# Attention values as the stationary operand, probabilities divided on ScalarE, x loaded by channel, and new engine orders in a hybrid decoder layer

## The chip, the cores and the metric

One core of a Trainium2 chip runs the whole kernel in one launch. The metric is device microseconds of one execution. Five engines work beside each other, each through its own list of instructions in order, and meet at semaphores: TensorE (PE, matrix products into the PSUM banks), VectorE (DVE), ScalarE (ACT), GpSimd (POOL) and SyncE (SP, which here only issues DMAs). Sixteen DMA engines serve the core.

## What is computed

One layer over 512 tokens of 1024 channels. A normed input goes through one projection; its columns feed a sliding-window attention (8 heads, 2 key heads, sinks and a relative bias) and a state-space part (SSD, 8 heads, chunks of 128). Both go through an output projection and are added to x. Then a mixer picks, for every token and each of 8 heads, 16 of 16384 experts by two small searches, and every expert is a row of a down table and a row of an up table. All numbers are float32.

```python
def layer(h):
    xn = rms_norm(h, norm_mix); proj = xn @ w_in          # q, k, v, z, xbc, dt
    p = exp(scores - m); denom = sum(p) + exp(sink - m)
    attn = (p / denom) @ v
    ssd = rms_norm((ssd_scan(silu(conv(xbc)), dt, ...) + d_skip * xs) * silu(z), ssd_norm_w)
    h = h + concat([attn, ssd]) @ w_out
    xn = rms_norm(h, norm_ffn); q = xn @ w_query
    idx, gates = product_key_top_k(q, sub_keys1, sub_keys2)      # 8 heads x 16 experts a token
    act = gelu(expert_down[idx] . xn) * gates
    h = h + sum(act * expert_up[idx])
    return rms_norm(h, norm_final)
```

## The kernel before

The tokens are four tiles of 128 (index t for the tile, c for the SSD chunk and attention block, which are the same tokens). Each engine's work is one function body, and inside it small helpers are called in an order written out by hand; the order is different on each engine. A helper records its operations at its own line, so the profile's line is that of the helper.

**Projection.** SP loads x into `h` (four DMAs), the weights in 17 blocks of 128 columns into a ring of five slots, and the rest of the parameters between them. PE turns x by `turn_x` (L1105); DVE scales the turned x by the norm's weight into `xnT` (L703); `project_tile` (L1113) makes the first block tile by tile, and `project(n)` (L1126) the others, 16 matmul records each (8 parts of the channels, two passes). The norm's factor 1/rms of each token is applied behind the projection: ACT squares x, DVE takes the root, ACT makes four diagonals `r_diag`, and one PE matmul (L1386) with ones spreads them over the partitions as `r_all`. Another matmul (L1389) makes the bias line of the attention, which SP writes to HBM (`spread`, L273) and reads back skewed as `bias` (L277). SP's order is the loop over n: block n from 5 on waits for its slot, block 7 stands behind the wait and issue of the spread (at n = 6), block 10 behind the skewed read (at n = 9).

**SSD and attention, per tile.** PE: `ssd_start` (cumulative sums, transposes), `ssd_segments`, `ssd_diagonal`, `ssd_state`, `ssd_off`, `project_z` (L1141), `scores` (two parts), `turn_probs` (four parts, L1247), `attend` (L1260), `turn_mix` (L1277, part 0 for attention, part 1 for SSD), `out_half` or, for tiles 1 to 3, `pieces` of it (L1292). In `attend` the turned probabilities are the stationary operand, and the output has tokens on the partitions. DVE then divides it by the sum of the exponentials in `attended` (L862), PE turns it (`turn_mix(c, 0)`) and ACT copies it (`mixed(c, 0)`) into `mixT`, the operand of the output projection. ACT's `softmax(c, part)` makes the exponentials of four heads with a sum for each.

**Routing and experts.** After the output projection of tile 0, `norm_ffn_tile`, `transpose_normed`, `query(q)` (L1327), `keyed(q)` (L1336) and DVE's `search_halves`, `search_sums`, `search_indices` (to L930) give 16 experts a token for head q. POOL's `gather(s)` (L375) then fetches one expert for each of the 128 tokens: a row of 8 KB (down and up) to each partition, 1 MB in all, into slot s % 10 of a ring. There are 512 gathers. `dots` (L946) on DVE makes the product with the down half, `group` on ACT the gelu and a diagonal (L558), `experts` (L1353) on PE adds diagonal times up half into PSUM; for every fourth of the first 48 rows DVE adds it instead (`add_row`, L939). A slot is free again when that is done (`row_free`, `row_added`). The ten slots lie on memory that the earlier stages use, so `gather(s)` for s below 10 has waits of its own: slots 1 and 2 for the last z product, 3 for the last SSD product, 4 for the last normed SSD half, 5 for the last scores, 6 for the last attention product, 9 for the last turned halves. POOL also does a part of the SSD (`skip`, `gate`, `state_decay`, `add_off`) and issues its gathers between, in one order.

Of the kernel before, what the change touches and what calls it, by code (L numbers as in the profile page):

```python
# [90 lines left out]
def layer(nc, x, w_in_blocks, w_vd, norm_mix, conv_w, conv_b, dt_bias, a_log, d_skip, ssd_norm_w, sinks, w_out,  # L91
          rel_bias, bucket_line, norm_ffn, w_query, keys1_t, keys2_t, experts_du, norm_final, out):
    line_dram = nc.dram_tensor("line_scratch", (P, HEADS * LW), F32, kind="Internal").ap()
    with ExitStack() as ctx:
# [20 lines left out]
        xnT = slot(0, 4).rearrange("p (k t) -> p k t", k=KT)  # L115
# [131 lines left out]
        def _(sp):  # L247
            for t in range(NT):
                sp.dma_start(h[:, t, :], x[0, t * P:(t + 1) * P, :]).then_inc(sem(f"x_in{t}"), 16)
                if t == 0:  # L250
                    sp.dma_start(wmix[:], norm_mix).then_inc(sem("wmix_in"), 16)
            for n in range(NBLK):
                if n >= RING:
                    sp.wait_ge(sem("step_ps"), steps_through(LAST_IN_RING[n]))
                sp.dma_start(ring[:, ring_slot(n)], w_in_blocks[n].rearrange("p (k c) -> p k c", k=KT)
                             ).then_inc(sem(f"ring{ring_slot(n)}"), 16)
                if n == 0:
                    sp.dma_start(buckets, bucket_line).then_inc(sem("line_in"), 16)
                    sp.dma_start(rb[0:N_BUCKETS, :], rel_bias).then_inc(sem("line_in"), 16)
                if n == 1:  # L260
                    sp.dma_start(cw, conv_w).then_inc(sem("conv_in"), 16)
                    sp.dma_start(cb, conv_b).then_inc(sem("conv_in"), 16)
# [7 lines left out]
                if n == 6:  # L270
# [3 lines left out]
                if n == 9:  # L274
# [3 lines left out]
                if n == 11:  # L278
# [32 lines left out]
        def _(gp):  # L311
# [38 lines left out]
            def gather(s):  # L350
# [13 lines left out]
                elif s == 6:  # L364
                    gp.wait_ge(sem("pv_ps"), NT)
                elif s == 9:
                    gp.wait_ge(sem("mixS_ps"), NT)
                    gp.wait_ge(sem("mixA_ps"), NT)
# [18 lines left out]
            add_off(2)  # L387
            gather(0)
            gate(2)
            gather(1)  # L390
            skip(3)
            gather(2)
            gather(5)
            add_off(3)
            gather(3)
            gather(7)
            gate(3)
            gather(10)
            gather(4)
            gather(6)  # L400
            gather(8)
            gather(9)
            gather(11)
            gather(12)
            gather(13)
# [11 lines left out]
        def _(act):  # L417
# [78 lines left out]

            def turned(c, b):
# [8 lines left out]
            def mixed(c, part):  # L506

                act.wait_ge(sem(("mixA_ps", "mixS_ps")[part]), c + 1)
                copy(mixT[c][:, 4 * part:4 * part + 4, :], ps[MIX_BANKS[c][part]][:].rearrange("p (k t) -> p k t", k=4),
                     "mixT_sb")  # L510
# [58 lines left out]
            ssd_start(0)  # L569
            ssd_decay(0)  # L570
            softmax(0, 0)
            gates_z(0)
            softmax(0, 1)
            turned(0, 0)
            turned(0, 1)
            turned(0, 2)
            turned(0, 3)
            ssd_start(1)
            mixed(0, 1)
            mixed(0, 0)  # L580
            ssd_decay(1)
            softmax(1, 0)
            softmax(1, 1)
            squared_half(0)
            squared_half(1)
            turned(1, 0)
            transposed(0, 0)
            ssd_start(2)
            transposed(0, 1)
            turned(1, 1)  # L590
            gates_z(1)
            turned(1, 2)
            ssd_decay(2)
            query(0)
            keyed(0)
            turned(1, 3)
            gates_z(2)
            ssd_start(3)
            softmax(2, 0)
            softmax(2, 1)  # L600
            turned(2, 0)
            turned(2, 1)
            mixed(1, 1)
            query(1)
            turned(2, 2)
            keyed(1)
            turned(2, 3)
            exp_gates(0)
            group(0, 1)
            ssd_decay(3)  # L610
            gates_z(3)
            mixed(1, 0)
            mixed(2, 1)
            softmax(3, 0)
            turned(3, 0)
            softmax(3, 1)
            turned(3, 1)
            turned(3, 2)
            turned(3, 3)
            query(2)  # L620
            group(1, 1)
# [955 lines left out]
```

## Time and profile before

| | |
|---|---|
| median of the runs | 1552.19 us (1551.67 to 1552.53, 3 runs) |
| profiled execution | 1552.77 us, span 1550.8 us |
| granted TensorE clock, mean | 0.958 |
| busy: PE, DVE, ACT, POOL | 1334.8, 1071.3, 381.4, 652.2 us |
| gathers | 512, 536.9 MB |

The span is what the trace covers; the execution's own time is 2.0 us more. The shares of busy time are means over stages that differ: the stage up to about 250 us is the mixer and the first routing, and the rest is the expert stream, with the routing of the later heads inside it.

### The profile page before, as it was taken

What the parts mean: (1) busy time and instruction counts of PE and PEld (TensorE: products, weight loads), DVE (VectorE), ACT (ScalarE), POOL (GpSimd) and SP (SyncE); (2) the same over time, 40 slices, a digit from 0 to 9 for tenths busy, and PEclk for the clock granted to TensorE, in tenths of its full rate; (3) what the DMA queues carried; (4) which work ended last, traced back from release to release, by engine and by line L of the source; (5) the groups of instructions that cost most, each with busy time, mean ns of one, the idle gap of its engine ahead of it and who ended that gap; (6) DMA issues with size and microseconds to landing.
All of it is one profiled execution on the core that took longest, in us unless ns stands there. A gap on an engine that the chain in (4) does not pass through costs nothing.

```text
span 1550.8 us, 13813 instructions
## 1 busy us (share of the span) xinstructions
PE 1334.8 (86%) x4410; PEld 697.6 (45%) x4410; DVE 1071.3 (69%) x2664; ACT 381.4 (25%) x1017; POOL 652.2 (42%) x541
## 2 busy tenths in 40 slices
PE   7999999988788888888888888887888888888877
PEld 5457885443344444444444444443343444444433
DVE  3435698786676767676766686777777676767754
ACT  2113344111222222222222222222122222222221
POOL 0000225444454444454544454454554554544441
PEclk9999999999999999999999999999999999999998
DMA  4650039999999999999999999999999999999995
GB/s 165 134 230 28 1 149 387 412 417 421 416 421 421 422 414 422 421 422 422 421 406 420 406 416 421 422 415 422 415 409 422 397 422 421 415 421 420 417 412 225
DMA packets 87181, 568.71 MB, mean 367 GB/s; under 512 B 10019, under 2 KB 15428, under 8 KB 20676
## 3 DMA queue, kind: packets, MB, share of 16 engines
q0 software_dynamic: 73728, 536.90, 83.8%
q1 hardware_dynamic: 13380, 30.93, 6.0%
q8 instruction: 34, 0.56, 0.1%
q14 instruction: 39, 0.32, 0.1%
HBM read 564.13 MB, written 3.67 MB: 366 GB/s over the span
## 4 chain that ended last, share of the span: by engine, by line
DMA 51%; PE 33%; DVE 10%; issue 3%; ACT 3%; POOL 0%; SPq 0%; DVEq 0%; ACTq 0%; POOLq 0%
DMA arena<-in_experts_du_dram,arena 49%; PE ps L1353 22%; DVE arena L946 5%; PE ps L1126 4%; DMA arena<-in_w_in_blocks_dram 2%; PE ps L1292 2%; PE ps L1327 2%; ACT arena L558 1%; PE ps L1141 1%; DVE arena L958 1%; ACT arena L547 1%; PE ps L1149 0%; PE ps L1373 0%; DVE arena L843 0%; ACT arena L421 0%
## 5 line engine op out<-in xcount | busy, mean ns | idle before, releaser
L1353 PE MATMUL ps<-arena 128*128 128x512 f32 x1588 | 761.5, 627 | 115.0 <-ACT arena L558 114.9
L375 POOL DMA_INDIRECT arena<-in_experts_du_dram,arena x409 | 509.1, 1245 | 482.8 <-PE ps L1353 413.2
L1353 PEld LDWEIGHTS ps<-arena 128*128 128x128 f32 x1588 | 314.0, 202 | 529.9 <-issue 377.7
L946 DVE CUSTOM_DVE_ANT_0 arena<-arena,wide 128x1024 f32<-128x1024 f32 x204 | 246.8, 1225 | 118.6 <-DMA arena<-in_experts_du_dram,arena 118.0
L946 DVE CUSTOM_DVE_ANT_0 arena<-arena 128x1024 f32<-128x1024 f32 x205 | 248.1, 1225 | 108.3 <-DMA arena<-in_experts_du_dram,arena 107.4
L1353 PE MATMUL ps<-wide,arena 128*128 128x512 f32 x412 | 212.4, 641 | 74.8 <-ACT arena L558 74.8
L547 ACT ACTIVATE arena<-arena 128x4 f32<-128x4 f32 (+2 forms) x133 | 27.3, 205 | 919.5 <-DVE arena L946 919.5
L375 POOL DMA_INDIRECT wide<-in_experts_du_dram,arena x103 | 125.5, 1218 | 211.8 <-PE ps L1353 190.2
L558 ACT ACTIVATE arena<-ident,arena 128x128 f32<-128x128 f32 x500 | 160.6, 390 | 47.6 <-DVE arena L958 47.6
L1353 PEld LDWEIGHTS ps<-wide,arena 128*128 128x128 f32 x412 | 76.9, 196 | 176.0 <-ACT arena L558 97.8
L1126 PE MATMUL ps<-arena 128*128 128x512 f32 x192 | 84.5, 601 | 1.4 <-DMA arena<-in_w_in_blocks_dram 1.4
L1327 PEld LDWEIGHTS ps<-arena,wide 128*128 128x128 f32 x640 | 74.4, 192 | 8.6 <-issue 8.6
L946 DVE CUSTOM_DVE_ANT_0 wide<-wide 128x1024 f32<-128x1024 f32 x52 | 63.7, 1225 | 19.1 <-DMA wide<-in_experts_du_dram,arena 18.4
L1327 PE MATMUL ps<-arena,wide 128*128 128x128 f32 x640 | 74.7, 275 | 0.0
L946 DVE CUSTOM_DVE_ANT_0 wide<-wide,arena 128x1024 f32<-128x1024 f32 x51 | 62.4, 1223 | 16.1 <-DMA wide<-in_experts_du_dram,arena 15.7
L421 ACT ACTIVATE arena<-ps 128x256 f32<-128x256 f32 (+1 forms) x109 | 49.0, 449 | 46.4 <-PE ps L1327 20.0
L329 POOL TENSOR_TENSOR wide<-arena,hrow 128x512 f32<-128x512 f32 x4 | 4.7, 1168 | 128.7 <-ACT arena L421 128.6
L1126 PEld LDWEIGHTS ps<-arena 128*128 128x128 f32 x192 | 36.8, 193 | 48.4 <-issue 46.2
L1292 PE MATMUL ps<-wide,arena 128*128 128x512 f32 x128 | 57.5, 593 | 0.0
L958 DVE SCALAR_TENSOR_TENSOR arena<-arena 128x4 f32<-128x4 f32 (+2 forms) x133 | 29.6, 223 | 37.0 <-ACT arena L547 36.9
L893 DVE MAX8 arena<-arena 128x8 f32<-128x128 f32 x64 | 15.6, 285 | 50.6 <-ACT arena L421 50.6
L1327 PEld LDWEIGHTS ps<-arena 128*128 128x128 f32 x384 | 44.7, 192 | 5.3 <-issue 5.3
(177 smaller groups left out, 1012.0 us busy)
## 6 DMA issues: line engine op xcount, KB each, us to landing
arena<-in_w_in_blocks_dram SPq DMA_DIRECT2D x17, 512.0 KB, 8.3
arena<-in_experts_du_dram,arena POOLq DMA_INDIRECT x409, 13.7
wide<-in_w_query_dram SPq DMA_DIRECT2D x5, 1024.0 KB, 10.0
wide<-in_w_out_dram SPq DMA_DIRECT2D x1, 4096.0 KB, 18.2
h<-in_x_dram SPq DMA_DIRECT2D x4, 512.0 KB, 6.4
arena<-in_w_query_dram SPq DMA_DIRECT2D x2, 1024.0 KB, 6.5
wide<-in_experts_du_dram,arena POOLq DMA_INDIRECT x103, 12.9
line_scratch<-arena SPq DMA_DIRECT2D x1, 1536.0 KB
```

Source lines behind the costliest of these rows:

```text
L375: gp.indirect_dma_start(rows[b], None, experts_du, bass.IndirectOffsetOnAxis(ap=idx[:, (q // PH) % 2, q % PH * TOPK + i:q % PH * TOPK + i ...
L421: link(act, nc.scalar.activation(o, i, func, **kw), name, n)
L547: nc.scalar.activation(gel[:, part], pre[:, part], ACT.Gelu).then_inc(sem("gelu"), 1)
L558: nc.scalar.activation(diag(s), ident[:], ACT.Copy, scale=actv[:, s % 16:s % 16 + 1]).then_inc(sem("diag"), 1)
L893: half_step(s_, v.max(pval[:, s_, 0:8], sc[s_]))
L946: v.tensor_tensor_reduce(down, down, xn2[s // SLOTS % 2], 1.0, 0.0, ALU.mult, ALU.add, pre[:, s % 16:s % 16 + 1]).then_inc(sem("dots"), 1)
L958: v.scalar_tensor_tensor(actv[:, part], gel[:, part], gsum[:, q % 2, 1:2], eg[:, q % 2, part], ALU.mult, ALU.mult).then_inc(sem("act_ready ...
L1126: last = mm(bank[:], ring[:, ring_slot(b), k, :], xnT[:, k, :], start=(k == 0), stop=(k == KT - 1))
L1141: last = mm(ps[z_bank(t)][:, i * P:(i + 1) * P], xnT[:, k, t * P:(t + 1) * P], ring[:, ring_slot(NXB + 5 + i), k, :], start=(k == 0), stop ...
L1292: ins = mm(ps[out_bank(c, b)][:], mixT[c][:, k, :], wo[:, k, b * 512:(b + 1) * 512], start=(k == 0), stop=(k == KT - 1), skip_group_check= ...
L1327: last = mm(ps[query_bank(q)][:, j * P:(j + 1) * P], w[:, k, j, :], xn2T[:, k, :], start=(k == 0), stop=(k == KT - 1))
L1353: last = mm(acc(t, b)[:], diag(s), up[:, b * 512:(b + 1) * 512], start=(s % SLOTS == 0), stop=False, skip_group_check=True)
```

## The change

Four things change together.

- **x by channel.** The host also hands over x turned, `x_t`, by tile and channel. SP loads it straight into `xnT`, now laid out `(t k c)`, before x itself; the first tile and the first weight block come in two halves each. DVE scales it in place; `turn_x` is gone. The output of `project` is written through a view of four tiles, since its moving operand is now four pieces of 128 columns. On SP x comes behind block 1, block 7 is issued ahead of the spread, and the skewed read and `w_out` stand at n = 11. On PE `project(1)` and `project(2)` run before the two small matmuls L1386 and L1389.
- **Values stationary.** `attend` takes the values of one key head as stationary and the turned probabilities of two heads (256 columns, two pieces) as moving operand. The output comes out turned, with the heads' channels on the partitions, two key heads in the two halves. `turn_mix` for attention and the multiplication on DVE are gone; `mixed(c, 0)` copies from the product's bank, and the rows of `w_out` are put in another order on the host.
- **Division first.** DVE's `attended(c)` only makes the reciprocal. ACT's new `divide(c, part)` scales the probabilities of four heads, and `turn_probs` waits for that.
- **Orders.** The order of the helpers on PE, DVE, ACT and POOL is written anew from the first SSD step to row 47 of the expert stream, and two waits of the early gathers (slots 7 and 8) come in.

```diff
+            for b in range(2):
+                part = slice(4 * b, 4 * b + 4)
+                sp.dma_start(xnT[:, 0, part], x_t[0].rearrange("p (k c) -> p k c", k=KT)[:, part]
+                             ).then_inc(sem(("first_x", "xt_in0")[b]), 16)
+                if b == 0:
+                    sp.dma_start(wmix[:], norm_mix).then_inc(sem("wmix_in"), 16)
+                sp.dma_start(ring[:, 0, part], w_in_blocks[0].rearrange("p (k c) -> p k c", k=KT)[:, part]
+                             ).then_inc(sem(("first_in", "ring0")[b]), 16)
+            for t in range(1, NT):
+                sp.dma_start(xnT[:, t], x_t[t].rearrange("p (k c) -> p k c", k=KT)).then_inc(sem(f"xt_in{t}"), 16)
+            block_in(1)
             for t in range(NT):
                 sp.dma_start(h[:, t, :], x[0, t * P:(t + 1) * P, :]).then_inc(sem(f"x_in{t}"), 16)
...
-                    last = mm(bank[:], ring[:, ring_slot(b), k, :], xnT[:, k, :], start=(k == 0), stop=(k == KT - 1))
+                    last = mm(bank[:].rearrange("p (t c) -> p t c", t=NT), ring[:, ring_slot(b), k, :], xnT[:, :, k, :], start=(k == 0), stop=(k == KT - 1))
...
+            def divide(c, part):
+
+                act.wait_ge(sem("inv_sum"), c + 1)
+                k0 = 0 if c else P
+                for hh in range(4 * part, 4 * part + 4):
+                    copy(prob[:, hh, k0:], prob[:, hh, k0:], "prob_norm", scale=sm[:, 11, hh:hh + 1])
...
-                dve.wait_ge(sem("pv_ps"), c + 1)
                 if c:
-                    dve.wait_ge(sem("mixA_ps"), c)
-                go(v.tensor_tensor(heads(mix_a), heads(ps[B_SUM][:]), per_head(sm[:, 11, :]), ALU.mult), "mixA_ready")
+                    dve.wait_ge(sem("prob_norm"), SH * c)
+                go(v.reciprocal(sm[:, 11, :], sm[:, 11, :]), "inv_sum")
...
-                pe.wait_ge(sem("prob_exp"), 9 * c + 2 * b + 2)
+                pe.wait_ge(sem("prob_norm"), SH * c + 2 * b + 2)
...
+                by_key = probT.rearrange("p (a g) (i k q) -> p a g i k q", a=2, k=2, q=P)
+                for part in range(2):
+                    pe.wait_ge(sem("pt_sb"), 4 * c + part + 3)
                     for kb in range(0 if c else 1, 2):
+                        for kv in range(KV_HEADS):
+                            half = slice(HD * kv, HD * kv + HD)
+                            to = ps[B_SUM][half, part * 256:part * 256 + 256].rearrange("p (i q) -> p i q", i=2)
+                            last = mm(to, v_sb[:, c - 1 + kb, half], by_key[:, part, kv, :, kb, :],
+                                      start=(kb == 0 or c == 0), stop=(kb == 1))
```

The new order on POOL from `add_off(2)` on is `skip(3)`, gathers 0 and 7, `add_off(3)`, gathers 3 and 5, `gate(2)`, gather 1, `gate(3)`, gathers 2, 4, 9, 6, 8, 10, 13, 12, 11, and then 14 and on in order. The new order on PE for tiles 0 to 2 (cut) is:

```python
            ssd_start(0); scores(0, 0); ssd_segments(0); scores(0, 1); project_z(0); ssd_state(0); ssd_diagonal(0)
            turn_probs(0, 0); ssd_start(1); turn_probs(0, 1); ssd_segments(1); turn_probs(0, 2); ssd_state(1)
            turn_probs(0, 3); attend(0); turn_mix(0); scores(1, 0); out_half(0, 0); ssd_off(1); scores(1, 1)
            out_half(0, 1); project_z(1); turn_probs(1, 0); transpose_normed(0, 0); turn_probs(1, 1); ssd_diagonal(1)
            transpose_normed(0, 1); turn_probs(1, 2); turn_probs(1, 3); ssd_start(2); attend(1); ssd_segments(2)
            scores(2, 0); ssd_state(2); query(0); ssd_off(2); scores(2, 1); keyed(0); ssd_diagonal(2); query(1)
            project_z(2); turn_probs(2, 0); ssd_start(3)
```

On DVE the segments of tile 0 now stand behind its maxima, and `scores(2, 0)`, `ssd_norm(1)`, `scores(2, 1)`, `maxima(2)` stand ahead of `search_halves(0)`; `ssd_state(2)`, `attended(2)`, `ssd_diagonal(2)` stand between it and `search_sums(0)`. The output projection's additions for tiles 1 to 3 come later among the rows of heads 1 and 2.

## Rows read from the trace of the kernel before

**Rows 1.** The page, DMA queues: kind, packets, MB, share of 16 engines.
```profile
q0 software_dynamic: 73728, 536.90, 83.8%
```

**Rows 2.** Busy time by stretches: length, engines (instructions), granted clock, DMA share, GB/s.
```profile
210.00:220.00 10.00, 9.39 (x84) 9.04 (x83) 8.77 (x34) 9.11 (x25) 4.11 (x3) 1.00 0.86 342
220.00:230.00 10.00, 7.89 (x63) 6.62 (x63) 9.22 (x21) 5.34 (x9) 0.87 (x1) 1.00 0.19 79
...
250.00:260.00 10.00, 10.00 (x27) 4.63 (x26) 9.49 (x17) 1.57 (x5) 5.94 (x5) 1.00 0.99 404
...
1050.00:1100.00 50.00, 40.10 (x122) 19.65 (x120) 38.12 (x109) 12.15 (x34) 25.84 (x21) 1.00 1.01 421
```

**Rows 3.** GpSimd timeline, gathers: start, us, instruction [idle before <- releaser].
```profile
195.57 1.13 POOL L375 DMA_INDIRECT wide<-in_experts_du_dram,arena  x1 [9.14 <-DVE arena L930]
...
229.13 0.94 POOL L375 DMA_INDIRECT arena<-in_experts_du_dram,arena  x1 [13.54 <-DVE arena L843]
...
243.21 0.94 POOL L375 DMA_INDIRECT arena<-in_experts_du_dram,arena  x1 [0.82 <-PE ps L1260]
...
248.28 1.16 POOL L375 DMA_INDIRECT arena<-in_experts_du_dram,arena  x1 [2.77 <-PE ps L1277]
```

**Rows 4.** VectorE timeline, first norm and the dot of row 15.
```profile
21.98 0.17 DVE L680 TENSOR_SCALAR sq<-ss 128x4 f32<-128x4 f32 x1
...
268.68 1.23 DVE L946 CUSTOM_DVE_ANT_0 arena<-arena 128x1024 f32<-128x1024 f32 x1 [1.24 <-DMA arena<-in_experts_du_dram,arena]
```

**Rows 5.** Chain of waits, projections: start, us, what.
```profile
28.86 15.37 PE ps L1126 x32
44.25 28.81 DMA arena<-in_w_in_blocks_dram
...
87.65 34.33 PE ps L1126 x80
```

**Rows 6.** ScalarE timeline, start of the run.
```profile
4.54 1.06 ACT L421 ACTIVATE arena<-h 128x1024 f32<-128x1024 f32 x1 [2.45 <-DMA h<-in_x_dram]
...
10.57 1.06 ACT L421 ACTIVATE arena<-h 128x1024 f32<-128x1024 f32 x1 [0.34 <-DMA h<-in_x_dram]
...
25.02 1.70 ACT L421 ACTIVATE arena<-ident,ss 128x128 f32<-128x128 f32 x4 [13.30 <-issue]
```

**Rows 7.** TensorE timeline, start of the run and projection 7.
```profile
11.89 3.78 PE L1113 MATMUL ps<-arena 128*128 128x128 f32 x16 [2.16 <-DMA arena<-in_w_in_blocks_dram]
...
26.78 1.12 PE L1386 MATMUL ps<-arena,ones 128*128 128x512 f32 x2 [2.73 <-ACT arena L421]
...
73.11 7.13 PE L1126 MATMUL ps<-arena 128*128 128x512 f32 x16 [1.42 <-DMA arena<-in_w_in_blocks_dram]
```

**Rows 8.** Groups of instructions, 121 to 260 us: count | busy us, mean ns.
```profile
L1260 PE MATMUL ps<-arena 128*128 128x64 f32 x112 | 13.0, 274 | 0.0
...
L421 ACT ACTIVATE arena<-arena,sm 128x256 f32<-128x256 f32 x24 | 12.2, 508 | 23.3 <-DVE sm L852 22.6
...
L421 ACT ACTIVATE arena<-ps 128x256 f32<-128x256 f32 x13 | 5.0, 383 | 8.9 <-DVE arena L770 4.0 <-PE ps L1336 2.4 <-PE ps L1247 1.6
...
L1199 PE MATMUL ps<-state,arena 128*128 128x256 f32 x12 | 3.1, 384 | 0.0
...
L862 DVE TENSOR_TENSOR arena<-ps,sm 128x512 f32<-128x512 f32 x4 | 2.8, 692 | 0.4 <-PE ps L1260 0.3
```

**Rows 9.** SyncE timeline, the DMA issues of the line spread and the bias.
```profile
37.76 0.33 SPq L273 DMA_DIRECT2D line_scratch<-arena  x1
...
70.87 0.38 SPq L277 DMA_DIRECT2D arena<-line_scratch  x1
```

**Rows 10.** Chain of waits: output product, z product and search.
```profile
158.51 6.87 PE ps L1292 x16
...
165.81 7.15 PE ps L1141 x64
...
185.93 0.48 DVE arena L893 x2
```

## The prediction on record

> **What bounds the kernel now.** I read the page's queue table first. The gather queue moves 536.90 MB [rows 1], which is 512 gathers of 1.049 MB, one row pair of the expert tables for every token of a tile. Then the busy time by stretches: from 250 us on the DMA engines are full, and so they stay in the middle of the run, at 421 GB/s [rows 2]. One gather then takes 1.049/421 = 2.49 us, and 512 take 1275 of the 1550.8 us. Behind 250 us no engine sets the time, the stream does. Ahead of it the reader is to see a hole: in 220 to 230 the DMA share is 0.19 while VectorE (DVE) is busy 9.2 of 10 us [rows 2]. GpSimd's own timeline says what held the stream there: gather 0 leaves at 195.57 when the routing of head 0 is done, gather 5 stands 13.5 us for the last scores (DVE L843) and leaves at 229.13, gather 6 waits for the last attention product until 243.21, gather 9 leaves at 248.28 [rows 3]. Each row slot of the ring lies on memory of the mixer, so each of the first ten gathers waits for one step of it. Row 15 comes in at 268.68, and its dot product waits for it alone [rows 4]: 16 rows are in, and the other 496 follow at the pace of the DMA. So I forecast when 16 rows are in. What is behind that moment (496 x 2.49 = 1235 us, the later weight loads, the last experts) I carry over unchanged, and a microsecond won at this point is one won at the end.
>
> The first 122 us hang on TensorE (PE): projections from 28.86 us on, a weight block issued at 44.25 that lands 28.8 us later, and projections again until 87.65 + 34.33 = 121.98 [rows 5]. I call this end T0. Five projections take 34.33 us, so one takes 6.87.
>
> **x by channel.** The change removes PE's transposes of x and the wait for x before them. It adds 2.1 MB of loads, halves of the first tile and of the first weight block in front; x itself comes behind block 1. Before, 0.52 MB were there at 4.54 us, 2.1 MB at 10.57 [rows 6] and the first block, 2.62 MB in all, at 11.89 [rows 7]: 1.3 us for the last 0.52 MB. By the same bytes all of the turned x and block 0 are in at 11.9, block 1 at 13.2. DVE's scaling is now from SBUF to SBUF; a 128x512 pass costs 0.69 by its nearest row [rows 8], so two take 1.4: the last half is scaled at 13.3. Eight matmuls of 0.24 us (16 in 3.78, [rows 7]) end at 15.2. Projections 1 and 2 now run before the matmul that spreads the norm: 13.7 us, to 28.9. The norm's and the line's matmuls cost 2.1 (from 26.78 to 28.86, [rows 5, 7]), to 31.0. Before, the third projection after the first began at 28.86 + 15.37 = 44.23. That is 13.2 us earlier. The 15.37 us for two projections are 1.6 more than 13.7, after PE had stood; if PE pays this again the gain is 11.6.
>
> What this is hidden by: x itself is in at 13.2 + 4 x 1.3 = 18.4, its last square 1.3 later, the norm's small steps 3 us (from 21.98 to 25.02, [rows 4, 6]), its four diagonals 1.7 [rows 6], so 24.4, with 4.5 us of cover under the projections. Block 2 lands by 19.7 and is wanted at 22. The line spread took from 37.76 to 70.87, 33.1 us [rows 9], and block 7, issued behind it, made PE wait 1.42 us [rows 7]. Now the line is ready at about 33, the spread ends at 66, block 7 goes ahead of it, and block 8 lands some 2.2 us behind it, at 68.3. PE wants it after five projections and the values, at 31.0 + 34.3 + 7.4 = 72.7 (the values ran from 80.24 to 87.65, [rows 5, 7]). So the stall goes, nothing takes its place, and there are 4 us of cover. In sum T0 moves by 13.2 + 1.4, less 0.9 of the 1.6 us that may return: by 13.7, to 108.3, with bounds of 107 and 110.
>
> The moving operand of a projection is now four pieces of 128 columns. No row of before has that. Below: the same cost. Above: four separate matmuls of 128 columns, 7.15/64 = 0.112 us each [rows 10], 0.447 for 0.429, which is 3.4 us over 12 projections. I take nothing and keep 3.4 for the range.
>
> **Attention.** The product with the values stationary costs PE the same: 16 matmuls of 256 columns at 3.1/12 = 0.26 us are 4.1 us a tile, against 32 at 13.0/112 = 0.116, which are 3.7 [rows 8]. What goes is one DVE pass of 0.69 [rows 8] and four transposes a tile. What comes is eight scalings a tile on ScalarE (ACT): 0.43 each by the four diagonals [rows 6], 0.38 and the handover by a 256-wide copy [rows 8], 3.4 us a tile and 13.7 in all, for 2.8 won on DVE. They stand between the softmax and the turning of the probabilities. The Trainium skill's page "ScalarE: Activation LUTs", section "Rules for kernel authors", sends multiplications to VectorE and not to ScalarE; this trace agrees on the price, 3.4 against 0.69. By that rule alone the change would lose, and the sum would be the ScalarE rival below. On the path I find the divisions of tile 0 only; those of tile 1 run under the norm of tile 0's rows, and the others behind the routing.
>
> **The orders, walked from T0.** With the durations of [rows 8, 10] and the code's waits, in us after T0. The maxima of tile 0 now come before the segments, softmax ends at 14, the divisions at 20.6, attention at 23.6, the output product begins at 25.5 and, with two SSD steps moved out of it, ends at 41.2; before it ended at 158.51 + 6.87, 43.4 after T0 [rows 10]. The normed rows are turned at about 53. But then ssd_start, attention of tile 1 (3.5), segments, scores and state stand before query(0) on PE, which begins at 62.1, and on DVE scores, maxima and attended(2), which waits for the softmax of tile 2 (eight of 0.51 and their accumulators, 5.3 us, [rows 8]), stand before the sums of the search. Before, the search began at 185.93 and the first gather left at 195.57 [rows 3, 10], 73.6 after T0. Now the search ends at 85 and gather 0 leaves at 85.6. So routing gives back 12.0 of the 13.7 us, and gather 0 leaves at about 194.
>
> The gain lies behind it, since more of the mixer is done by then: the last scores are read at 95 (before 107, by gather 5), the last z product ends at 102.4, the last mixed half is ready at 111, the last attention product at 116 (before 121, by gather 6). On GpSimd the order is now 0, 7, 3, 5, 1, 2, 4, 9, 6, 8: they leave at 85.6, 93.6, 96.3, 97.6, 102.5, 107, 111, 112, 116, 117. The ring of ten is full at 225.5, against 248.28. skip(3) now stands ahead of gather 0 and waits for ACT's copy of tile 3's x, which I have at 84.4; it is done 0.4 us after the routing.
>
> At 2.49 us each, with two query weights (2.1 MB, 5 us) between them, the ten are in at 231.5. Gathers 10 to 15 wait for rows to come free: PE frees row 0 at 110 and DVE reaches the dots of rows 2 and 3 at 118, so they leave between 227 and 240, just ahead of the DMA; six more make 16 rows at 246.5. Against 268.7 that is 22.2 us. Of that I take off 4: the walk has some 40 handovers between engines at 0.05 to 0.1 us, and the trace has single ones well above. Gain 18.
>
> **Sum.** The profiled execution took 1552.8 us (a span of 1550.8 and 2.0 around it), 0.6 over the median of the runs shown. 1552.8 - 18 = 1534.8; in the runs' terms 1534. Bounds: without the 4 us and with T0 at 107, 23.5 us, 1529; with T0 at 110, the 3.4 for pieces and 8 for handovers, about 9, 1543.
>
> **Rivals.** ScalarE becomes the chain: the divisions of tiles 0, 2 and 3 all lie on the path, 3 x 3.4 = 10 us more than walked, which leaves 8: 1545. For it: ACT waits on DVE and PE, strictly in order, and now has the turned copies, the divisions and tile starts in one line. For it too: ACT is busy 9.1 of 10 us in 210 to 220. Against: 5.3 in the next 10 and 1.6 in 250 to 260 [rows 2].
>
> The stream follows the routing: if the rest comes as long after gather 0 as before (248.28 - 195.57 = 52.7), only 1.6 us are won: 1551, no change. For it: gather 0 opens the queue, GpSimd being in order. Against: it is not the routing that gather 5 and gather 6 wait for [rows 3].
>
> Slower: the pieces of the moving operand cost PE more than their columns. 12 projections have 192 matmuls; 0.09 us more on each, 0.52 for 0.429, eats the 18 us, and from there the change loses; at 0.55 (23 us) it ends at 1534 + 23 = 1557. For it: no row has such an operand. Against: matmuls of 128 columns at 0.112 us.
>
> Better than walked: T0 at 107, no lost handovers, and the mixer's last steps 3 us ahead of the walk: 26 us, 1526.
>
> **How the numbers follow.** The forecast case (1529 to 1543) has 0.62, ScalarE 0.18, the stream behind the routing 0.06, pieces 0.07, better 0.07. Time 1534. The range 1526 to 1548 holds the first two and most of the better case, 0.83. Faster by over 0.2% (3 us, about what a measurement of this kernel can tell): 0.62 + 0.18 + 0.07 = 0.87; within 0.06; slower 0.07.
>
> **What would show it.** Right: the last projection ends near 108 with 6.87 us for each; no wait for a weight block near 72; gather 0 near 194 and the tenth gather near 226; row 15 in at 246 to 251; from there the stream as before. Wrong: projections over 7 us (pieces), ACT late before the turned probabilities of tile 2 or 3, or holes in the DMA share after 230, which would mean that rows come free too late and that the early ring is lost again.

## The result, and the profile after

The changed kernel takes 1558.67 us (median of 6 runs, 1556.66 to 1562.32), the kernel before 1552.28 beside it (6 runs). The ratio is 1.0043, with an interval of 1.0031 to 1.0055: slower by 6.4 us, where I had forecast 18 us less. The profiled execution took 1562.3 us with a span of 1560.6, against 1552.8 and 1550.8.

The start went nearly as walked. The chain of waits of the changed kernel (start, us, what):

```profile
17.90 13.73 PE ps L1149 x32
33.23 34.53 PE ps L1149 x80
...
75.18 34.33 PE ps L1149 x80
...
135.20 7.08 PE ps L1313 x16
...
270.78 3.45 PE ps L1313 x8
274.24 0.67 SPq L302
274.95 32.13 DMA arena<-in_w_query_dram
307.12 5.89 PE ps L1348 x32
```

T0 is 75.18 + 34.33 = 109.51 us, against 121.98 before [rows 5]. Five projections with the operand in four pieces take the same 34.33 us, and the wait for a weight block [rows 7] is gone. The last lines are new: for 32 us (in this execution, the slowest of the six) the end of the run hangs on one load, that of the fifth query weight, and on the product that waits for it.

GpSimd's timeline of the changed kernel, gathers 0, 5 and 8 and one far behind them:

```profile
199.11 1.14 POOL L388 DMA_INDIRECT wide<-in_experts_du_dram,arena  x1 [0.29 <-POOL wide L339]
...
210.09 0.94 POOL L388 DMA_INDIRECT arena<-in_experts_du_dram,arena  x1 [0.30 <-issue]
...
231.53 0.94 POOL L388 DMA_INDIRECT arena<-in_experts_du_dram,arena  x1 [0.30 <-issue]
...
322.32 0.99 POOL L388 DMA_INDIRECT wide<-in_experts_du_dram,arena  x1 [30.46 <-PE ps L1374]
```

Gather 0 leaves 3.5 us later than before, where I had it 1.6 us earlier; gather 5, whose slot waits for the last scores, leaves 19 us earlier; and the ring of ten is full at 231.53 and not at 248.28 [rows 3]. So far the stream is 17 us ahead. But at 322.32 a gather leaves after GpSimd has stood 30.46 us for TensorE. The busy time by stretches shows both (columns as in [rows 2]):

```profile
210.00:220.00 10.00, 7.04 (x53) 5.97 (x52) 9.34 (x24) 7.19 (x20) 4.43 (x4) 0.96 0.98 381
220.00:230.00 10.00, 9.08 (x44) 4.44 (x42) 9.11 (x42) 8.53 (x17) 2.90 (x4) 0.86 1.02 392
...
250.00:260.00 10.00, 7.79 (x24) 3.95 (x23) 7.23 (x12) 1.19 (x4) 3.15 (x4) 0.83 0.99 400
...
290.00:300.00 10.00, 0.00 (x0) 0.00 (x0) 3.94 (x7) 0.00 (x0) 1.68 (x1) 0.55 1.02 409
300.00:310.00 10.00, 2.88 (x13) 2.88 (x14) 0.00 (x0) 0.00 (x0) 0.00 (x0) 0.50 0.61 229
310.00:320.00 10.00, 10.00 (x41) 6.34 (x40) 2.35 (x4) 2.06 (x6) 0.00 (x0) 0.93 0.00 1
```

The hole of 220 to 230 [rows 2] is filled: the DMA share is 1.02 there. A new hole stands at 310 to 320, with a share of 0.00; and 20 us ahead of it, in 290 to 300, TensorE and ScalarE do nothing at all. The reader follows it back engine by engine, each in its own timeline. VectorE (row 15's dot at 257.53, before at 268.68 [rows 4]; then the weights of a group), ScalarE and TensorE of the changed kernel:

```profile
257.53 1.22 DVE L973 CUSTOM_DVE_ANT_0 arena<-arena 128x1024 f32<-128x1024 f32 x1
...
317.65 0.22 DVE L985 SCALAR_TENSOR_TENSOR arena<-arena 128x4 f32<-128x4 f32 x1 [23.71 <-ACT arena L567]
```

```profile
316.93 0.38 ACT L434 ACTIVATE arena<-ps 128x256 f32<-128x256 f32 x1 [35.31 <-PE ps L1357]
317.35 0.20 ACT L567 ACTIVATE arena<-arena 128x4 f32<-128x4 f32 x1
```

```profile
282.91 3.60 PE L1374 MATMUL ps<-arena 128*128 128x512 f32 x8
307.12 5.89 PE L1348 MATMUL ps<-arena 128*128 128x128 f32 x32 [20.62 <-DMA arena<-in_w_query_dram]
```

VectorE waits for a gelu (L567), which on ScalarE stands behind a copy of scores, which waits for TensorE's `keyed` (L1357), which in the new order stands behind `query(4)`; and that waits 20.62 us for its weight. The product itself then takes 5.89 us, against 3.73 in the kernel before: behind the standstill the granted clock is 0.50 in 300 to 310, the lower of its two levels (1.2 and 2.4 GHz). Without the weights of the group no row is added, no slot comes free, and the gathers stop. SyncE's timeline, the line spread, the skewed read and the load of that weight:

```profile
33.84 0.31 SPq L284 DMA_DIRECT2D line_scratch<-arena  x1
...
65.82 0.39 SPq L288 DMA_DIRECT2D arena<-line_scratch  x1
...
274.24 1.74 SPq L302 DMA_DIRECT2D arena<-in_w_query_dram  x2
```

Before, the same load was issued at 278.81 and the product began at 344.63, without a wait (SyncE's and TensorE's timelines of the kernel before):

```profile
278.81 1.33 SPq L292 DMA_DIRECT2D arena<-in_w_query_dram  x2
```

```profile
344.63 3.73 PE L1327 MATMUL ps<-arena 128*128 128x128 f32 x32
```

The new order asks for the weight at 307.12 - 20.62 = 286.5, 58 us earlier, and issues its load only 4.6 us earlier, since SyncE waits twice before it. First it waits for TensorE's experts of the first 16 rows, whose diagonals lie in the memory that the weight goes to; they end at 270.78. Then it waits for the output product of tile 1, whose operand lies there too; its last pieces run from 270.78 to 274.23 (in the chain above, L1313 ahead of SPq). In the kernel before, `pieces(12, 16)` stand ahead of `experts(12, 4)` on TensorE; in the new order they stand behind, so SyncE waits some 3.4 us more. What the load would bring 3.4 us earlier, no run shows.

### The profile page after: what moved, and what is told of

Its sections match the earlier page's. It is cut to its first block, busy times and chain, and to the rows that moved or that the text cites. A ratio compares the mean times of both kernels' runs of the same rounds, so it can differ in the third digit from the quotient of the medians.

```text
span 1560.6 us, 13643 instructions
## 1 busy us (share of the span) xinstructions
PE 1328.9 (85%) x4306; PEld 686.7 (44%) x4306; DVE 1072.4 (69%) x2660; ACT 394.4 (25%) x1047; POOL 651.4 (42%) x541
## 4 chain that ended last, share of the span: by engine, by line
DMA 45%; PE 38%; DVE 9%; ACT 5%; issue 2%; POOL 0%; SPq 0%; DVEq 0%; ACTq 0%
DMA arena<-in_experts_du_dram,arena 43%; PE ps L1374 25%; PE ps L1149 5%; DVE arena L973 4%; PE ps L1348 3%; ACT arena L434 2%; PE ps L1313 2%; DMA arena<-in_w_query_dram 2%; ACT arena L578 1%; DVE arena L985 1%; ACT arena L567 1%; PE ps L1136 1%; DVE arena L872 1%; DVE sm L878 1%; PE ps L1172 0%
## 5 line engine op out<-in xcount | busy, mean ns | idle before, releaser
L567 ACT ACTIVATE arena<-arena 128x4 f32<-128x4 f32 (+2 forms) x133 | 27.3, 205 | 903.3 <-DVE arena L973 903.2
L1348 PE MATMUL ps<-arena 128*128 128x128 f32 x384 | 47.1, 283 | 20.6 <-DMA arena<-in_w_query_dram 20.6
L1313 PE MATMUL ps<-wide,arena 128*128 128x512 f32 x128 | 58.6, 605 | 0.9 <-DVE arena L744 0.9
L339 POOL TENSOR_TENSOR wide<-arena,hrow 128x512 f32<-128x512 f32 x4 | 4.5, 1126 | 122.1 <-ACT arena L434 122.0
```

What stands on the lines that cost most here:

```text
L567: nc.scalar.activation(gel[:, part], pre[:, part], ACT.Gelu).then_inc(sem("gelu"), 1)
L1313: ins = mm(ps[out_bank(c, b)][:], mixT[c][:, k, :], wo[:, k, b * 512:(b + 1) * 512], start=(k == 0), stop=(k == KT - 1), skip_group_check= ...
L1348: last = mm(ps[query_bank(q)][:, j * P:(j + 1) * P], w[:, k, j, :], xn2T[:, k, :], start=(k == 0), stop=(k == KT - 1))
```

## The experiments

Theory: the mixer's part of the change works, and the wait of `query(4)` takes it back. Rivals: ScalarE's divisions hold the walk up; or the early ring is worth nothing, and x by channel alone is the gain.

**1. `query(4)` back to its place among the rows.**

```diff
             experts(20, 4)
-            query(4)
...
             experts(36, 4)
+            query(4)
             pieces(40, 44)
```

> The changed kernel with query(4) moved on TensorE from behind the experts of rows 20 to 23 to behind those of rows 36 to 39; nothing else. Theory A (TensorE's wait of 20.6 us for the weight of head 4, which is issued at 274 us and lands at 307, emptied the row ring and turned a gain into a loss): no wait for that weight, no hole in the DMA share between 300 and 330 us, 1538 to 1546 us, 13 to 20 below the changed kernel and faster than before. Rival B (the stream was held anyway, by late rows or by ScalarE, and the wait only shows where): 1552 to 1560 us.

1539.84 us (6 runs, 1538.13 to 1544.1), ratio to before 0.991 [0.989, 0.993]. TensorE's timeline of this kernel has no wait ahead of the product:

```profile
329.30 3.73 PE L1348 MATMUL ps<-arena 128*128 128x128 f32 x32
```

One line of order is worth 1558.67 - 1539.84 = 18.8 us, and the rest of the change is 13.2 us faster than the kernel before (1553.06 beside it). The kernel before was timed beside each group of runs: 1552.28 with the changed kernel, 1553.06 with experiments 1 to 4, 1553.68 with 5, 7, 9 and 10, 1553.63 with 6 and 8. A difference taken across groups is good to 1 or 2 us.

**2. The same, with the divisions left out.** The probabilities are not divided; ScalarE makes one small copy for each half in their place. (The gathers then fetch other rows, as many of them.)

```diff
-                for hh in range(4 * part, 4 * part + 4):
-                    copy(prob[:, hh, k0:], prob[:, hh, k0:], "prob_norm", scale=sm[:, 11, hh:hh + 1])
+                copy(sm[:, 10, 0:1], sm[:, 11, 0:1], "prob_norm")
```

> As q4_late, and the eight divisions a tile on ScalarE are left out (the probabilities stay undivided; one small copy signals in their place). Theory A2 (the divisions of tiles 2 and 3 lie on the path to the first ten gathers and cost some 10 us of the 22 that were walked): the tenth gather leaves 6 to 10 us earlier and the time is 6 to 10 us below q4_late. Rival: the divisions are hidden, the time is within 2 us of q4_late.

1540.95 us (4 runs), ratio 0.9909 [0.9885, 0.9933]: no gain that these intervals can tell, and not the 6 to 10 us of the theory. Gather 0 then waits for the routing on VectorE and leaves later, not earlier, than the 198.39 of experiment 1, and the tenth gather leaves at 232.44 and not at 230.80 (GpSimd's timeline of this kernel):

```profile
199.07 1.14 POOL L388 DMA_INDIRECT wide<-in_experts_du_dram,arena  x1 [3.63 <-DVE arena L956]
```

So in the new orders the divisions are hidden, and the theory that they cost the lost part of the walk falls.

**3. The kernel before with x by channel alone** (the first hunks of the diff, SyncE's order with them).

> Before with x by channel alone (the loads, the scaling from SBUF, the new order on SyncE, projections 1 and 2 ahead of the norm's matmul); attention and the later orders as before. If the start is worth what it is at its place: the last projection ends at about 109.5 instead of 122.0, everything behind it 12 us earlier, 1538 to 1542 us. Rival (the later stage gives it back, for instance because a weight lands later than it is wanted): 1547 us or more.

1542.27 us (4 runs), ratio 0.992 [0.9895, 0.9944]. GpSimd's timeline, gathers 0 and 5:

```profile
183.18 1.13 POOL L385 DMA_INDIRECT wide<-in_experts_du_dram,arena  x1 [9.15 <-DVE arena L940]
...
216.71 0.94 POOL L385 DMA_INDIRECT arena<-in_experts_du_dram,arena  x1 [13.53 <-DVE arena L853]
```

Both leave 12.4 us ahead of their rows in [rows 3], with the same idle time in front of them: a shift of the whole mixer, and the time falls by 10.8.

**4. The kernel before with `query(4)` directly behind `query(3)`.**

```diff
             query(3)
+            query(4)
...
             pieces(36, 40)
-            query(4)
```

> Before with query(4) moved on TensorE to directly behind query(3), some 40 us earlier, and nothing else. The weight of head 4 landed there at about 323 us and TensorE reaches the new place at about 304. Theory A: TensorE waits 10 to 19 us for the weight, a hole in the stream follows, 8 to 18 us slower than before, 1560 to 1570. Rival B: the ring of ten rows carries the stream over the wait, within 3 us of before.

1566.0 us (4 runs), ratio 1.0081 [1.0057, 1.0105]. TensorE's timeline shows the same wait in a kernel that has nothing else of the change:

```profile
317.67 6.33 PE L1327 MATMUL ps<-arena 128*128 128x128 f32 x32 [13.69 <-DMA arena<-in_w_query_dram]
```

**5. `query(4)` in the middle**, behind `experts(28, 4)`; else as in the changed kernel.

> The changed kernel with one line moved: TensorE's query(4) stands behind the experts of order 28 (tile 4), eight orders later than in the changed kernel and eight earlier than in the kernel before. Theory (the wait of query(4) for its weight, which lands some 32 to 44 us after its issue at about 272, is what costs the gain): TensorE gets to it near 300 to 305, the weight lands near 307 to 316, so the stall is about half of the 20.6 us of the changed kernel, 5 to 12 us, and the time lies between the two places that have been timed (1558.7 and 1539.8), at 1543 to 1553. Rival (it is another consequence of the place, such as the order of the products behind it, and not the length of the wait): no stall in front of query(4) to speak of, and a time like one of the two ends, within 2 us.

1549.83 us (10 runs), ratio 0.9975 [0.9959, 0.9992]: between the two places. The wait is shorter than expected, 4.34 us, but the time is 10 us over that of experiment 1. TensorE's and VectorE's timelines say where a part of the rest is:

```profile
312.63 6.14 PE L1348 MATMUL ps<-arena 128*128 128x128 f32 x32 [4.34 <-DMA arena<-in_w_query_dram]
```

```profile
322.24 0.69 DVE L894 TENSOR_TENSOR h<-h,ps 128x512 f32<-128x512 f32 x1 [10.44 <-PE ps L1313]
```

VectorE waits 10.44 us, from 311.80 to 322.24, for pieces of the output product that stand behind `query(4)`. Of these, 0.8 us are the rest of the wait for the weight, 6.0 the product and 3.6 the first pieces. The product is again longer than its 3.73 us; the granted clock is 0.66 in 310 to 320. So 10 us stand against a wait of 4.34 and some 2.4 more in the product: the place may have a price without the wait too, as this run's rival had it, but no run has the weight there in time and shows it.

**6. Head 4's weight in fewer packets**, in the changed kernel with `query(4)` early. The blocks that the weight goes to touch in pairs, so one transfer takes pieces of 1,024 bytes and two take the ends.

```diff
-            for j in range(2):
-                sp.dma_start(w_head[4][:, :, j, :], w_query[4].rearrange("p (k j c) -> p k j c", k=KT, j=2)[:, :, j, :]
+            flat = slot(14, 4)
+            sp.dma_start(flat[:, 384:3968].rearrange("p (k c) -> p k c", k=7)[:, :, 0:256],
+                         w_query[4][:, 128:1920].rearrange("p (k c) -> p k c", k=7)).then_inc(sem("wq_in4"), 16)
+            for to, at in ((0, 0), (3968, 1920)):
+                sp.dma_start(flat[:, to:to + P], w_query[4][:, at:at + P]).then_inc(sem("wq_in4"), 16)
```

> The changed kernel as it is, query(4) in its new place behind order 20, with one load written otherwise: head 4's weight lies in blocks that touch (the second block of one k and the first of the next), so it is loaded in pieces of 1,024 bytes and two of 512 for each partition: 1,152 packets instead of 2,048, the same bytes into the same places, issued at the same point. Theory (the place of query(4) costs what it waits for its weight, and beside the gathers a load takes its time by its packets, some 53 in a us): the weight lands some 22 us after its issue at 274, near 296 instead of 307, the wait in front of query(4) falls from 20.6 us to about 10, and the time from 1558.7 to 1546 to 1553. Rival (the load's time goes by its bytes, 26 GB/s beside the gathers): it lands near 307 as before, and the time is 1556 to 1561.

1554.97 us (10 runs), ratio 1.0007 [0.9996, 1.0018], between the two expectations. TensorE's timeline, and the DMA queues (packets, MB, share of the engines) in 280 to 290:

```profile
303.22 6.27 PE L1350 MATMUL ps<-arena 128*128 128x128 f32 x32 [17.02 <-DMA arena<-in_w_query_dram]
```

```profile
q0 software_dynamic: 500, 3.66, 87.8%
q1 hardware_dynamic: 499, 0.51, 14.7%
```

The wait fell by 3.6 us and the time by 3.7 (by some 5, if each is taken against the kernel before beside it), so the time goes with the wait, as far as intervals of some 2 us can tell. Beside the gathers (q0) the load (q1) still moves one packet for each of theirs, and with larger pieces twice the bytes (0.51 MB for 0.27). It landed less early than I had worked out: of the 2,048 small packets of the changed kernel 957, nearly half, had come through after 300, when the gathers ran dry, and not at the slow pace.

**7 and 8. The weight in more packets**, in the kernel of experiment 1: pieces of 256 and of 128 bytes.

```diff
-            for j in range(2):
-                sp.dma_start(w_head[4][:, :, j, :], ...
+            for j in range(2):
+                for e in range(4):
+                    piece = slice(32 * e, 32 * e + 32)
+                    sp.dma_start(w_head[4][:, :, j, piece], ...
```

> The changed kernel with query(4) behind the experts of order 36 (1539.8 us), where head 4's weight is loaded in pieces of 256 bytes instead of 512: four transfers instead of two, the same bytes, twice the packets. Theory (beside the gathers the DMA engines take one packet of each queue in turn, so that a load's time goes by its number of packets): the load takes about twice the 44 us that it took, lands 70 to 90 us after its issue at about 271, at 341 to 360, while TensorE asks for it at 329; a stall of 12 to 30 us appears in front of query(4), and the time is 1548 to 1568. Rival (the engines share by bytes, or the load is late for the place of its issue alone): it still lands after about 44 us, near 315, and the time is 1538 to 1542.

> The kernel with query(4) behind order 36 (1539.8 us), head 4's weight loaded in pieces of 128 bytes: 8,192 packets, the same bytes. Pieces of 256 bytes gave 1550.3 in the median with a wide spread, and the profiled execution of them had no wait in front of query(4), since the gathers paused near 300 and the load caught up; so that run decided nothing on the time. Theory (by packets): in 280 to 300 the load moves some 54 packets a us as before, now 0.07 MB in 10 us; the pause lets some 2,500 more through, and at 329, when TensorE asks, half of the packets are still to come; a wait of 15 to 35 us, and 1552 to 1570. Rival (by bytes): no wait, and 1538 to 1542.

256 bytes: 1550.3 us, but from 1538.9 to 1560.78 over 10 runs, ratio 0.9977 [0.9947, 1.0007]. The profiled execution (1543.74) had no wait at `query(4)`; it was one of the faster ones. The verdict on the time is open, and why it spreads was not settled. 128 bytes: 1556.55 us (10 runs, 1553.87 to 1562.69), ratio 1.0019 [1.0005, 1.0032], and TensorE's and SyncE's timelines and the queues in 280 to 290 are:

```profile
345.86 5.63 PE L1351 MATMUL ps<-arena 128*128 128x128 f32 x32 [14.86 <-DMA arena<-in_w_query_dram]
```

```profile
271.48 61.49 SPq L304 DMA_DIRECT2D arena<-in_w_query_dram  x8
```

```profile
q0 software_dynamic: 567, 4.13, 98.3%
q1 hardware_dynamic: 567, 0.07, 4.6%
```

The same bytes to the same place, 16.7 us slower, and only the pieces and the issues are more. In 280 to 290 the queues move packet for packet again. But SyncE also takes 61.49 us for its eight issues, to 332.97, where the two of experiment 1 take 1.48; how much of the late landing is theirs was not separated.

**9. Experiment 1 without x by channel**: x by row and turned on TensorE, SyncE's order of before.

> The kernel with query(4) behind the experts of order 36 (1539.8 us), but x goes back to what it was: loaded by row, turned on TensorE, multiplied into its copies, and SyncE's loads in the order of the kernel before. So it is the new attention and the new orders without x by channel. Theory (x by channel brings nearly the whole gain, since x by channel alone gave 1542.3): 1548 to 1553. Rival (the shorter walk from the last projection to the first gather, walked at some 9 us, is also worth that much in the time): 1545 or less.

1550.42 us (10 runs), ratio 0.9973 [0.9961, 0.9985]. New attention and new orders (with `query(4)` late) are worth 3.3 us by themselves; x by channel is worth 10.6 on top of them.

**10. x by channel and the new attention, in the old orders** but for the places that the new attention needs (the reciprocal moves up on VectorE, directly behind the maxima).

> The kernel before with x by channel (1542.3 us) and the new attention as well: values stationary, the output turned as it comes out, probabilities divided on ScalarE ahead of it; the orders of the engines stay as before but for the places that the new attention needs. Theory (attention and orders are worth some 2 us together, and the divisions are hidden behind VectorE): 1539 to 1545. Rival (without the new orders the divisions stand in ScalarE's way, some 4.3 us for each of four tiles): 1550 or more.

1556.12 us (10 runs), ratio 1.0015 [1.0003, 1.0026]: the rival was right, and the attention costs 1556.12 - 1542.27 = 13.9 us in the old orders. ScalarE's and TensorE's timelines show the place, the softmax of one tile:

```profile
205.49 0.51 ACT L434 ACTIVATE arena<-arena,sm 128x256 f32<-128x256 f32 x1
...
206.86 4.29 ACT L434 ACTIVATE arena<-arena,sm 128x256 f32<-128x256 f32 x8 [0.53 <-DVE sm L888]
```

```profile
207.96 2.19 PE L1269 MATMUL ps<-ident,arena 128*128 128x128 f32 x8 [5.54 <-ACT arena L434]
```

Eight exponentials, the reciprocal and 4.29 us of divisions now follow one another, and TensorE stands for them; VectorE stands 3.21 us for the exponentials ahead of its reciprocal. No run left the divisions out in these orders, so their part of the 13.9 us is argued from the rows and not shown. The last scores come later on VectorE, and gather 5 with them: it leaves at 227.77 (216.71 in experiment 3), and the DMA share of 220 to 230 is 0.08.

**All of them by one view.** The megabytes that the DMA engines move in 200 to 400 us, from the busy time by stretches. The rows of the kernel before, of the changed kernel and of experiment 1:

```profile
200.00:400.00 200.00, 177.15 (x693) 100.20 (x692) 158.88 (x366) 58.36 (x146) 87.40 (x70) 0.97 0.91 367
```

```profile
200.00:400.00 200.00, 157.92 (x529) 82.46 (x526) 143.44 (x335) 46.45 (x118) 77.20 (x66) 0.89 0.89 350
```

```profile
200.00:400.00 200.00, 174.71 (x597) 90.97 (x596) 157.37 (x372) 52.25 (x133) 87.89 (x75) 0.96 0.99 398
```

The last number is the GB/s. The difference to the 367 of before, times 200 us, at the 417 GB/s of 350 to 1500 (414 to 418 in the runs), is the time that it should bring. "Wait" is that of `query(4)`, "span" the difference of the span to the 1550.8 of before.

| kernel | median us | wait us | GB/s, 200 to 400 | worked out us | span us |
|---|---|---|---|---|---|
| changed | 1558.67 | 20.6 | 350 | +8.2 | +9.8 |
| 1 query(4) late | 1539.84 | 0 | 398 | -14.9 | -12.1 |
| 2 no divisions | 1540.95 | 0 | 395 | -13.4 | -11.0 |
| 3 x by channel alone | 1542.27 | 0 | 391 | -11.5 | -10.9 |
| 4 before, query(4) early | 1566.0 | 13.7 | 339 | +13.4 | +11.9 |
| 5 query(4) in the middle | 1549.83 | 4.3 | 376 | -4.3 | -4.3 |
| 6 fewer packets | 1554.97 | 17.0 | 358 | +4.3 | +3.2 |
| 7 pieces of 256 bytes | 1550.3 | 0 | 393 | -12.5 | -9.0 |
| 8 pieces of 128 bytes | 1556.55 | 14.9 | 359 | +3.8 | +4.3 |
| 9 without x by channel | 1550.42 | 0 | 361 | +2.9 | +5.9 |
| 10 attention, old orders | 1556.12 | 0 | 361 | +2.9 | +5.5 |

The end of every profiled execution is told within 3.5 us by what the DMA engines have moved by 400 us. It tells of that execution and not of the median: that of experiment 9 was the slowest of its ten, that of experiment 7 one of the faster ones.

## Why the prediction was wrong

**The failed step** is the sentence "What is behind that moment (496 x 2.49 = 1235 us, the later weight loads, the last experts) I carry over unchanged". It was not unchanged: the new order reaches to row 47, and on TensorE `query(4)` had moved from behind `experts(36, 4)` to behind `experts(20, 4)`. I named the later weight loads and priced no wait for them, though the wait was in the code and the load's landing in the trace. TensorE's wait of 20.6 us came instead, and the place of that one product cost 18.8 us (experiment 1 takes it away, 4 brings it into the kernel before, 5, 6 and 8 change its size). No rival of mine was this one. One of the signs that I had written down for being wrong, holes in the DMA share after 230 because rows come free too late, did come, but what held the rows was the weight of head 4 and not a step of the mixer.

**The size of the gain** was too large by single terms, not by its mechanism. With `query(4)` late the change is worth 13.2 us, inside the bounds of 9 and 23.5. T0 came at 109.51 for 108.3: the first projection ended 2.7 us late (17.90, not 15.2), and part of that came back, since the two behind it took 13.73 us and nothing more. I had let TensorE wait for the last scaled half, with eight matmuls to follow; it had work in hand throughout, as its timeline in the changed kernel shows:

```profile
8.31 9.59 PE L1136 MATMUL ps<-arena 128*128 128x128 f32 x56 [0.40 <-DMA arena<-in_w_in_blocks_dram]
```

Then the walk: `query(0)` 61.4 us after T0 for 62.1, the search's end 87.8 for 85, gather 0 89.6 for 85.6, gather 8 122.0 for 117. The walk is 5 us short at the tenth gather, where I took off 4 for handovers. Gather 0 was not released by the routing, which ended 1.8 us ahead of it, but by `skip(3)` on GpSimd, which waited until 197.77 for ScalarE's copy of x; ScalarE's divisions of tile 2 stand ahead of that copy. What I had too short is the stretch between the tenth gather and row 15: 26.0 us (257.53 - 231.53), for 21 walked and 20.4 before. Row 15's dot no longer waits for its row; it stands in VectorE's own order. The stream by then does not end where the 16th row ends, so the lead at that row, 11.2 us, does not tell how far the stream is ahead, and my sum was made at the wrong mark. Of the 13.2 us x by channel alone brings 10.8 (experiment 3); the new attention and orders add some 2.4, or 3.3 by themselves (experiment 9), which is little beside the intervals of these runs. So the second rival named above the experiments is nearly right: the earlier ring, with the new attention, is worth little.

**x by channel** came as costed: spread ready at 33.84 (33), read back at 65.82 (66), no wait near 72, and of the 12.4 us by which it moves the gathers 10.8 reach the end when nothing else is changed. **Attention** was costed too high on TensorE: I took 4.1 us a tile from the rows of 256 columns, and the 16 matmuls of a tile took 1.95, against 3.7 before. TensorE's timeline of the changed kernel:

```profile
165.00 1.95 PE L1283 MATMUL ps<-arena 128*64 128x256 f32 x16
```

They use 64 of 128 columns as stationary operand, and the two key heads write different halves of the partitions; no run asks whether two of them run beside each other. The divisions were 0.54 us each and not 0.43, so 4.3 a tile. They cost nothing that could be told in the new orders (experiment 2), and stood in a chain that lost 13.9 us, with the rest of the attention, in the old ones (experiment 10). The Trainium skill's page "ScalarE: Activation LUTs", section "Rules for kernel authors", sends multiplications to VectorE. Experiment 10 is in line with that rule, and experiment 2 shows an order in which breaking it costs nothing that was measured. The prices that I set beside it, 3.4 against 0.69 us, were of unlike work, 2,048 columns and 512; by the column they are 2.1 ns (0.54/256) on ScalarE and 1.35 (0.69/512) on VectorE.

**The rivals.** "ScalarE becomes the chain" falls for this kernel by experiment 2; for the old orders the rows of experiment 10 speak for it. "The stream follows the routing" falls: gather 0 is 3.5 us later than before and the ring is full 17 us earlier. The pieces of the moving operand cost nothing: 34.33 us for five projections in both kernels. That rival had forecast a slower kernel; slower it became, for a reason that none of them had.

**What stays open**: what `query(4)` in its early place would cost if its weight were there in time (experiment 5 hints that it is not nothing), what an earlier issue of the load would bring, and the spread of experiment 7. The best version found is experiment 1, 0.991 of the kernel before.

## What to carry to other kernels

Where an order is written anew, walk it to its last line, and for each instruction that moves up ask whether the load it waits for can move up as far; here the product moved 58 us and its load 4.6. In a kernel that a stream of transfers bounds, count the bytes moved by a fixed time past the last change: here one number told the end of every profiled execution within 3.5 us. A cost that is hidden is hidden by an order: the same divisions cost nothing that could be told in one and stood in a chain that lost 13.9 us in the other.

## What the runs showed of the hardware

Beside a full stream of gathers a load is served by packets, not by bytes. The DMA queues of the changed kernel in 280 to 290 us:

```profile
q0 software_dynamic: 528, 3.84, 92.3%
q1 hardware_dynamic: 530, 0.27, 9.4%
```

One packet of each queue for one of the other: 7.3 KB of a gather against 512 bytes of the load, 27 GB/s beside 384. The 1 MB lands 44 us after its issue in the kernel before, and 33 in the changed one, where the gathers run dry on the way; pieces of 1,024 and 128 bytes gave 499 to 500 and 567 to 567 packets, 0.51 and 0.07 MB. The Trainium skill's page "DMA: Bandwidth & Descriptors", section "Queues, rings and completion order", says that an engine goes round the queues it has work for, a packet at a time. In the profile's count of packets the traces agree (528 and 530).

A VectorE pass over 128x512 takes 0.69 us [rows 8], but up to 1.6 here when GpSimd has an elementwise operation at the same time and all operands of the pass lie in SBUF. In the stretches up to 400 us of these traces no such pass with an operand in PSUM takes over 0.8 us. VectorE's and GpSimd's timelines of the changed kernel:

```profile
166.79 1.58 DVE L804 TENSOR_TENSOR arena<-arena,dtv 128x512 f32<-128x512 f32 x1
168.40 0.69 DVE L808 TENSOR_TENSOR arena<-arena,sm 128x512 f32<-128x512 f32 x1
...
188.26 0.69 DVE L838 TENSOR_TENSOR state<-state,ps 128x512 f32<-128x512 f32 x1
```

```profile
166.78 1.04 POOL L339 TENSOR_TENSOR wide<-arena,hrow 128x512 f32<-128x512 f32 x1 [5.27 <-ACT arena L434]
...
188.37 1.27 POOL L352 TENSOR_TENSOR wide<-wide,arena 128x512 f32<-128x512 f32 x1 [11.71 <-DVE arena L833]
```

The pass that starts with GpSimd's takes 1.58 us and ends 0.55 after it, the one behind it 0.69; the pass at 188.26, with an operand in PSUM, takes 0.69 beside another. In the kernel before one pass began 0.05 us ahead of GpSimd's operation, at 175.74: it kept its 0.69, and GpSimd's took 1.54 in place of 1.04. No run here took GpSimd's work away, so what it cost the walk was not measured.
